# A hybrid encoder block on eight cores: the down projection in seven block products over a pair of token tiles

## What was changed

The down projection is done for both tiles of a pair at once, in groups of seven block products like gate/up: two tiles by two output blocks of 128, with the contraction over half of the FFN width (11 times two blocks). The first half runs between gate/up block 12 and the rest, the second half behind gate/up; its partial sums go to DRAM as float32 (`ffd`) and are loaded back as seeds of the second half. The second half of pair 1 stays plain (`dn_plain`, weights converted during pair 1's gate/up). Other down weights are loaded as float32 and cast by the transfer. VectorE also makes the block sums of the hidden activations (`hidden_sum`). Within a group the first product is copied to the bank that the next output continues (`cs`, `bs`), for gate/up too. x1 goes to the output tensor at once, and the feed-forward part is added to it by accumulating DMA stores (`add_to_y`, `add_last_to_y`), except for ten blocks of the last tile. Weight ring, temporaries and the place of the hidden activations are laid out anew; the conversion of plain gate/up weights and the store of the next norm factor are gone.

```diff
+def block_groups(p):
+    out = [("gu", p, q, part) for q in range(STD_P, 12) for part in range(2)]
+    out += [("dn", p, 0, c2) for c2 in range(8)]
+    out += [("gu", p, q, part) for q in range(12, 22) for part in range(2)]
+    if p == 0:
+        out += [("dn", p, 1, c2) for c2 in range(8)]
+    return out
...
# TensorE
-            def dn_tile(p, par, side):
-                for c2 in range(8):
...
-                        for e2 in range(2):
-                            group(bb[e2], lambda k: w[:, k - 16 * ch, e2 * 128:(e2 + 1) * 128], lambda k: ffa(par, k), ks,
+            def product(G, m, bank, lhs, row, start):
+                size = 8 if G[0] == "gu" else 11
+                group(bank, lambda k: lhs[:, k * 128:(k + 1) * 128], lambda k: operand(G, row, k), range(size),
+                      start=start, lax=not start).then_inc(*mm_bg.of((m,) + G))
...
+            def block_products(p, side):
...
+                    product(G, "m1", a, quad(G, 0), 0, True)
+                    pe.wait_ge(*vec_bg(("S1",) + G))
...
+                    product(G, "m5", b, wsum(G, 0), 32, True)
+                    if P:
+                        m4(P)
+                    pe.wait_ge(*(vec_bg if G[0] == "dn" and G[2] else act_bg)(("cs",) + G))
+                    pe.wait_ge(*vec_bg(("S2",) + G))
...
+                    product(G, "m6", a, wsum(G, 1), 40, False)
...
+                    product(G, "m2", c, quad(G, 1), 8, False)
+                    pe.wait_ge(*vec_bg(("bs",) + G))
...
+                    product(G, "m3", b, quad(G, 0), 24, False)
...
+                    product(G, "m7", a, quad(G, 2), 16, False)
+                    side(i)
...
+            def dn_plain(par):
+                for c2 in range(8):
+                    st = ("dp", 1, par, c2)
...
+                        for k in range(22):
...
# VectorE, second half of pair 0
+                            tt(bank(("c",) + G)[:], bank(("a",) + G)[:], dtemp(G, 0), ALU.add).then_inc(*vec_bg.of(("cs",) + G))
+                        ve.wait_ge(*vec_bg(("S4",) + G))
+                        tt(quad(G, 0), quad(G, 1), wsum(G, 1), ALU.subtract).then_inc(*vec_bg.of(("S3",) + G))
...
+                            for o in (1, 3):
+                                ve.wait_ge(*d_in[dslot(G, o)](G))
+                                tt(dtemp(G, o), dtemp(G, o), S5T[:], ALU.add).then_inc(*vec_bg.of((f"p{o}",) + G))
...
+                        tt(bank(("b",) + G)[:], bank(("a",) + G)[:], s5, ALU.add).then_inc(*vec_bg.of(("bs",) + G))
+                    if N:
+                        weight_sums(N, G)
...
+                    if P and P[0] == "dn" and P[2]:
+                        add_squares(P)
...
+                    if p == 0 and i >= 47:
+                        for n in range(4 * (i - 47), 4 * (i - 46)):
+                            next_operand(n)
...
# GpSimd queue
-                        convert(wd_bf[c][:, i * 2816:(i + 1) * 2816].rearrange("p (a b) -> p a b", b=1408),
-                                w_dn_d[c][:, i * 2816:(i + 1) * 2816].rearrange("p (a b) -> p a b", b=1408), i, ("wd", c, i))
+            def convert_down(n):
+                c, i = divmod(n, 4)
+                convert(wd_bf[c][:, i * 1408:(i + 1) * 1408], w_dn_d[1][c][:, i * 1408:(i + 1) * 1408], i, ("wd", c, i))
...
+            def add_last_to_y(par, i):
+                pool.wait_ge(*vec_tl(("sc", 1, par, i)))
+                pool.wait_ge(*x1_out[par][i // 2](("x1", 1)))
+                pool.dma_start(out=yT[2 + par][:, i, :], in_=ffl(par, i), accum_op=ALU.add).then_inc(
+                    *te_out[i].of(("y", par), 16))
...
+                if st[0] == "gu" and p == 1 and st[2] == 2 and st[3] < 38:
+                    convert_down(st[3] - 6)
...
# SyncE queue
-                            sp.dma_start(out=rsd[tp], in_=Tt[7][:]).then_inc(*rs_out[tp].of(tp, 16))
...
+                    if P and P[0] == "dn":
+                        store_ff(P, 2, (vec_bg if P[2] else act_bg)(("o2",) + P))
+                        store_ff(P, 3, vec_bg(("o3",) + P))
+                    if p == 0 and i < 32:
+                        load_chunk(i)
+                    if N and N[0] == "dn" and N[2]:
+                        load_ff(N)
+                    if p == 0 and 46 <= i < 54:
+                        for n in range(4 * (i - 46), 4 * (i - 45)):
+                            load_next_x(n)
+                    if G and G[0] == "dn":
+                        store_ff(G, 0, act_bg(("o0",) + G))
+                        store_ff(G, 1, act_bg(("o1",) + G))
```

More of the change, by code:

```diff
@@ L85, with plain_order, plain_unit @@
 CHAIN_PLAN, CHAIN_REST = chain_plan()
+def plain_order(par):
+    return [(q, e2) for q in ((0, 1, 2), (1, 2, 0))[par] for e2 in range(2)]
+def plain_unit(p, par, q, part):
+    return ("gu", p, par if q == 0 else 0, 2 * q + part)
+def block_groups(p):
[5 more added lines that the diff above has]
+    return out
@@ L88, in weight_plan, with turn @@
+GROUPS = [block_groups(p) for p in range(2)]
+LU, LD = 4096, 5632
+SUMS = 3 * LD
+WRING = SUMS + 4096
 def weight_plan():
-    stages = []
+    loads = []
+    def turn(slots, keys, size):
+        for i, key in enumerate(keys):
+            loads.append((key, size * slots[i % len(slots)], size))
     for p in range(2):
[L93 to L100, removed]
-            for c2 in range(8):
-                stages += [("dn", p, h, c2, ch) for ch in range(3)]
@@ L103, in weight_plan @@
[L103 to L113, removed]
+        turn((3, 0, 1, 2), [("in", p, j, half) for j in range(8) for half in range(2)], LU)
+        turn((3, 0, 1, 2), [("out", p, h, i) for h in range(2) for i in range(8)], LU)
@@ new lines, in weight_plan @@
+        turn((3, 0, 1, 2, 3, 0, 1, 2), [("gu", p, 0, u) for u in range(6)] + [("gu", p, 1, u) for u in range(2)], LU)
+        turn((3, 0, 1, 2), [("gu", p, 2, u) for u in range(6, 24)], LU)
+        turn((1, 2, 0), [("dn", p, 0, c2) for c2 in range(8)], LD)
+        turn((0, 1, 2, 3), [("gu", p, 2, u) for u in range(24, 44)], LU)
+        if p == 0:
+            turn((0, 1, 2), [("dn", p, 1, c2) for c2 in range(8)], LD)
+        else:
+            turn((0, 1, 2), [("dp", p, h, c2) for h in range(2) for c2 in range(8)], LD)
@@ L116, in build_program @@
+    place, before, there = {}, {}, []
+    for key, lo, size in loads:
+        place[key] = lo
+        before[key] = [k for k, a, b in there if a < lo + size and lo < b]
+        there = [(k, a, b) for k, a, b in there if k not in before[key]] + [(key, lo, lo + size)]
+    return [key for key, _, _ in loads], place, before
 def build_program():
-    nc = bass.Bass("TRN2", target_bir_lowering=False)
+    nc = bass.Bass("TRN2", target_bir_lowering=False, dynamic_dma_scratch_size=8192)
     xt = nc.dram_tensor("xt", [NTILE, 128, KC, TT], F32, kind="ExternalInput").ap()
@@ L138, in build_program @@
         XG = sb("XG", [128, 56, TT], BF16)
[L139 to L142, removed]
+        FF = sb("FF", [128, 2 * FC, TT], BF16)
+        WR = sb("WR", [128, WRING], BF16)
+        Tt = [sb(f"tt{i}", [128, TT], F32) for i in range(14)]
         consts = sb("constsb", [128, NCONST], F32)
@@ L249, in build_program, with cols256, gq, unit_of @@
-        GROUPS = [(k, q) for q in range(STD_P, 22) for k in ("g", "u")]
-        NG = len(GROUPS)
+        stages, place, before = weight_plan()
+        def cols256(st):
+            return WR[:, place[st]:place[st] + LU].rearrange("p (k n) -> p k n", n=256)
+        def gq(st, m, k):
+            o = place[st] + (2 * m + k // 8) * 1024 + (k % 8) * 128
+            return WR[:, o:o + 128]
+        def landed(st):
+            return unit_in[place[st]](st)
+        def unit_of(G):
+            return ("gu", G[1], 2, 2 * G[2] + G[3]) if G[0] == "gu" else G
@@ new lines, in build_program, with dtemp, dslot, sqd @@
+        DT = ((2, 3, 4, 13), (0, 1, 5, 6))
+        DR = DT[0] + DT[1]
+        S5T = Tt[10]
+        ACC = (Tt[11], Tt[12])
+        TS = (2, 3, 9, 10)
+        RS = [f32v(FF[:, 84 + 2 * i:86 + 2 * i, :]) for i in range(2)]
+        EC = [f32v(FF[:, 70 + 2 * i:72 + 2 * i, :]) for i in range(3)]
+        def dtemp(G, o):
+            return Tt[DT[G[3] % 2][o]][:]
+        def dslot(G, o):
+            return 4 * (G[3] % 2) + o
+        def sqd(G, o):
+            return half(7 + o, G[3] % 2) if o < 2 else half(9, o - 2)
@@ L251, in build_program, with ffl @@
+        def ffl(par, i):
+            if par == 0 or i < 12:
+                return f32v(XG[:, 32 * par + 2 * i:32 * par + 2 * i + 2, :])
+            lo = (70, 72, 74, 84)[i - 12]
+            return f32v(FF[:, lo:lo + 2, :])
         GT = (0, 1, 2, 3, 4, 5, 6, 9)
-        gt_of, gt_before = {}, {}
+        gt_of, gt_old = {}, {}
         def plan_temps():
-            ring = []
             for p in range(2):
[L257 to L270, removed]
+                for qs in (range(STD_P, 12), range(12, 22)):
+                    ring = []
```

(222 more changed lines are left out.)

853 lines of the change are left out of this document (368 added, 485 removed).

## The program it belongs to

```python
def reference(x, ...):                       # x (2, 8192, 2048) float32
    h = rms_norm(x, ln_mix_pre)
    gate_b, gate_c, u, v = split(h @ w_in)                  # 2048 -> 4 x 1024
    y_conv = head_norm(gate_b * short_conv_causal(gate_c * u, conv_w))
    y_pool = group_norm(multiscale_pool_causal(v) @ pool_w) * pool_scale
    x = x + rms_norm(concat(y_conv, y_pool) @ w_out, ln_mix_post)
    hf = rms_norm(x, ln_ffn_pre)
    ff = (silu(hf @ w_gate) * (hf @ w_up)) @ w_down         # 2048 -> 5632 -> 2048
    return x + rms_norm(ff, ln_ffn_post)
```

## Baseline

| | |
|---|---|
| time, median of 3 runs | 2583.52 us (2578.93 to 2592.4) |
| profiled execution | 2579.95 us, span 2578.4 us |
| spans of the 8 cores | 2559.1 to 2578.4 us |
| TensorE busy | 2462.6 us (96%), 11,576 matmuls |
| VectorE / ScalarE / GpSimd busy | 1067.2 / 638.2 / 164.3 us |
| DMA | 398.76 MB, mean 155 GB/s |
| granted TensorE clock, mean of a core | 0.981 to 0.986 |

### One profiled run, no edit

The page is one execution under the profiler, slowest core; times in us unless marked ns, Lnnn a source line. Parts: engine busy times, 40 slices in busy tenths (PEclk is TensorE's granted clock), DMA queues, the critical chain, the costliest instruction groups (busy, mean ns, idle before and its releaser), DMA issues.

```text
span 2578.4 us, 33719 instructions; the slowest of 8 cores (2559.1 to 2578.4 us)
## 1 busy us (share of the span) xinstructions
PE 2462.6 (96%) x11576; PEld 1108.1 (43%) x11576; DVE 1067.2 (41%) x1613; ACT 638.2 (25%) x1188; POOL 164.3 (6%) x312
## 2 busy tenths in 40 slices
PE   5899999999988999999999999999999999999995
PEld 2344444443433344444444444444444444444442
DVE  4545437444443444112225653474554554400213
ACT  2333334122222222111113333441222222111110
POOL 0000000000000000110000000000000000000000
PEclk9999999999998999999999999999999999999998
DMA  9879468999998993998874634655544545344762
GB/s 214 154 109 137 135 213 175 174 144 150 148 147 128 150 146 66 264 227 274 271 190 99 164 66 163 228 210 109 91 82 89 91 82 89 104 148 164 263 232 94
DMA packets 75782, 398.76 MB, mean 155 GB/s; under 512 B 8352, under 2 KB 10656, under 8 KB 45984
## 3 DMA queue, kind: packets, MB, share of 16 engines
q0 software_dynamic: 44800, 303.06, 57.0%
q1 hardware_dynamic: 30816, 93.55, 11.6%
HBM read 527.12 MB, written 71.83 MB: 232 GB/s over the span
## 4 chain that ended last, share of the span: by engine, by line
PE 81%; DMA 12%; DVE 3%; issue 1%; ACT 1%; SPq 0%; DVEq 0%; ACTq 0%; POOLq 0%
PE bank L298 74%; DMA tt<-xt 10%; PE bank L427 6%; DVE XG L865 2%; DMA F<-xt 2%; PE bank L303 1%; DMA rsd<-tt 1%; ACT tt L564 1%; DMA unit<-wd_bf 0%; DVE F L862 0%; DVE unit L862 0%; PE bank L347 0%; DVE XG L862 0%; SPq L1306 0%; DVE F L865 0%
## 5 line engine op out<-in xcount | busy, mean ns | idle before, releaser
L298 PE MATMUL bank<-XG,unit 128*128 128x512 bf16 x6960 | 1540.0, 382 | 41.7 <-ACT tt L567 36.8
L298 PEld LDWEIGHTS bank<-XG,unit 128*128 128x128 bf16 x6960 | 684.1, 98 | 881.3 <-issue 76.5
L298 PE MATMUL bank<-F,unit 128*128 128x512 bf16 x3072 | 668.9, 379 | 4.4 <-DMA unit<-wd_bf 4.4
L298 PEld LDWEIGHTS bank<-F,unit 128*128 128x128 bf16 x3072 | 300.4, 98 | 367.4 <-issue 5.3
L862 DVE TENSOR_TENSOR tt<-tt 128x512 f32<-128x512 f32 (+1 forms) x120 | 83.0, 692 | 523.7 <-ACT tt L564 509.1
L862 DVE TENSOR_TENSOR bank<-bank,tt 128x512 f32<-128x512 f32 x152 | 106.3, 700 | 402.7 <-PE bank L298 397.9
L564 ACT ACTIVATE tt<-bank 128x512 bf16<-128x512 f32 (+1 forms) x160 | 95.1, 596 | 620.6 <-PE bank L298 615.8
L567 ACT ACTIVATE tt<-bank 128x512 f32<-128x512 f32 x228 | 133.7, 595 | 369.6 <-PE bank L298 347.9
L862 DVE TENSOR_TENSOR unit<-unit 128x1024 bf16<-128x1024 bf16 x304 | 196.2, 686 | 10.0 <-PE bank L298 1.4
L427 PE MATMUL bank<-XG,unit 128*128 128x512 bf16 x768 | 177.2, 386 | 5.1 <-DVE XG L865 5.1
L862 DVE TENSOR_TENSOR F<-bank,tt 128x512 bf16<-128x512 f32 x138 | 95.3, 692 | 132.2 <-PE bank L427 58.1
(11 more groups left out here) (67 smaller groups left out, 760.7 us busy)
## 6 DMA issues: line engine op xcount, KB each, us to landing
unit<-wst_gu POOLq DMA_DIRECT2D x88, 1024.0 KB, 11.0
unit<-wd_bf POOLq DMA_DIRECT2D x64, 1024.0 KB, 7.2
unit<-wst_in POOLq DMA_DIRECT2D x32, 1024.0 KB, 11.2
unit<-wo_bf POOLq DMA_DIRECT2D x32, 1024.0 KB, 6.0
unit<-wd_bf POOLq DMA_DIRECT2D x32, 768.0 KB, 8.0
wd_bf<-wst_dn POOLq DMA_DIRECT2D x32, 704.0 KB, 20.9
F<-xt SPq DMA_DIRECT2D x32, 512.0 KB, 9.7
tt<-xt SPq DMA_DIRECT2D x64, 256.0 KB, 13.4
```

The source lines that it names most:

```text
L298: last = pe.matmul(bank[:, lo:lo + ncols], lhsT=lhs(k), rhs=rhs(k), start=start and n == 0, stop=stop and n == len(ks) - 1, skip_group_che ...
```

## Timing with the edit

The kernel now needs 0.55% less time.

The changed kernel takes 2569.09 us (median of 20 runs) against 2583.62 us: ratio 0.9945, 95% interval 0.9935 to 0.9955. The forecast was 2523 us.

What follows compares the result with a forecast made beforehand. The prediction took TensorE to bound the kernel. From 2583.5 us it subtracted 57 us for matmuls and 27 us for waits and added 24 us of charges, giving 2523 us, range 2497 to 2560.

Steps and rivals of the forecast that it cites:

- 264 matmuls fewer are 57 us.: Down projection: three of four half-width passes become seven-product groups, removing 264 matmuls at 0.215 us, 57 us off the path.
- 27 us of waits in pair 0's gate/up come back.: Pair 0's gate/up: less down-weight conversion and no norm-factor store and reload shorten waits for the next x; 27 us gained.
- The second down half costs 15 us, its transfers being about saturated.: Pair 0's second down half: float32 weights, partial sums and x, 3 MB per 16.6 us group, about saturate DMA; 15 us charged.
- VectorE, which the forecast put at 14 us of each group of 16.6 us: Pair 0's second down half: VectorE has some 14 us of work per 16.6 us group, a weight sum taking 940 ns.
- 9 us for the changes between stages and the accumulating stores at the end.: Stage changes and the end of the kernel: 9 us charged for the transitions and the accumulating stores.
- The strongest case against the forecast, 5 us of waiting in each of 24 groups: New down groups fail to hide chains of sums, loads and stores: 120 us cost, about 2618 us; slower given 0.07.

## Review

### Why the prediction was wrong

The direction was right: faster, by 0.55%. The size was not: 2523 us were forecast, and the range from 2497 us ended at 2560 us, below the 2569 us that came. The step that failed is a term put at nothing without a reason: the input projections of both pairs were taken as unchanged. They lose 26.4 and 37.4 us, and pair 1's output projection 7.8 us, 71.6 us in all, and this is the main cause. Moving eight weight conversions and the accumulating stores within one queue, with all arithmetic and all bytes kept, brought the kernel to 2520 us, 49 us less (39 to 59), and in its profile 63 of the 71.6 us were gone.

That this kernel lies near the forecast of 2523 us is luck and confirms no sum: the matmuls and waits removed gave 30 us more than forecast, the second down half cost 14 us more, and some 13 us of pair 1's input projection stayed lost.

Point by point:

- **"264 matmuls fewer are 57 us."** Right. The new groups run at 0.215 us a matmul (622 in 134 us), as the old ones did. Pair 1's gate/up and down, where little else changed, is 19.8 us shorter; its 88 matmuls are 18.9 us.
- **"27 us of waits in pair 0's gate/up come back."** The waits went, and the size was too small. ScalarE's wait for the next x fell from 85.7 to 5.3 us. In the kernel before, pair 0's gate/up and down lasted 832.3 us for 3,584 matmuls (16 of the next stage with them), which are 771 us at 0.215: 62 us of waiting and lower clock. In the changed kernel it is 4 us outside of the second down half. So about 57 us came back. I had counted a part of the waits that the profile lists by name, 36.8 us, and not the slow matmuls that follow a wait: in the kernel before, the granted clock was 0.87 from 720 to 800 us. That the conversions of the down weights made x late is argued, not shown: no run put them back alone.
- **"The second down half costs 15 us, its transfers being about saturated."** Right in kind, too small: from the half's 23rd matmul to the 16th of pair 1, 610 matmuls, it took 160.1 us, and at 0.215 us they are 131.2 us: 28.9 us more. The SyncE queue, which stands at a load of x while stores and loads of partial sums wait behind it, looked like the cause. It was not: with eight landing buffers for x instead of three the half took 156.2 instead of 156.8 us, and the stores of partial sums landed in 14.4 us instead of 4.4. With 6 MB less of x on top, and all instructions of the engines kept, it took 131.7 us. So the bytes are the limit, as the forecast had it; VectorE, which the forecast put at 14 us of each group of 16.6 us, was busy for 92 of 160 us. Whether fewer bytes alone would do it with three buffers was not tried. The Trainium skill, page "DMA: Bandwidth & Descriptors", section "Issuing engines are not separate DMA queues", says that transfers started by different engines end on the same 16 DMA engines and interleave there. The trace agrees: the same 1,408 KB load of down weights, started by GpSimd, landed in a median of 10.8 us in the first half (DMA share 0.64) and 12.6 us in the second (0.82), where SyncE moves x and the partial sums.
- **"9 us for the changes between stages and the accumulating stores at the end."** Near: the end grew by 4.7 us. The accumulating stores of pair 0, which run in pair 1's input projection, were not in it.
- **What the sum left out.** I summed over the stages that the change is about, and took the others as unchanged. The same diff took the input weights from five slots (buffers of the weight ring) to four, moved the conversions of the output weights (bfloat16 copies made in DRAM by DMA) so that six of eight stand between two loads (before: two of eight), and put 32 accumulating stores into the queue that loads weights. For pair 0's input stage that is the whole effect, for pair 1's all but some 13 us, and it was there to be read.

How the input stages lose. In pair 0 the GpSimd queue has nothing to issue until a slot is released, and the DMA idles (share 0.01 from 118 to 148 us). Then four loads and four conversions go out in 24 us. They land one after another, about 8 us apart, so each conversion delays every load behind it: the third load, issued at 163.6 us, landed 27.7 us later, and TensorE, which waited for it, went on at 191.57 us. TensorE waited 21.5 us for input weights in this stage, and the mean granted clock from 178 to 208 us, where the first two of these waits lie, was 0.85, which is some of the time at 1.2 in place of 2.4 GHz. With the conversions issued behind the loads of a burst, loads landed in a median of 10.1 instead of 23.5 us, and the stage ended at 298.6 instead of 330.2 us. A fifth slot alone did the same (299.7 us). So neither part is the cause by itself; the loss is their meeting.

In pair 1 the transfers were not the limit; the order was. The GpSimd queue stood 204 us at accumulating stores, whose operand VectorE scales at the end of a step, and the loads of weights stood behind them, though their slots were free: two loads at a time went out right behind a store. With the stores one step later, nothing else changed, TensorE's waits for weights fell from 27.4 to 3.5 us, pair 1's input projection from 275.0 to 251.2 us, and the kernel to 2538 us. Some 13 us of that stage's loss remain open: with the stores later they lie in its first 40 us, where the mean granted clock is 0.89 and then 0.77 in stretches of 20 us. That trace shows ScalarE there waiting 22.1 us for the last stores of partial sums to land, and TensorE then waiting 5.4 us for ScalarE; no run isolated this.

The strongest case against the forecast, 5 us of waiting in each of 24 groups, did not come as such: the 16 groups of the two first halves show no wait of TensorE, and the eight of the second half lost 28.9 us, 3.6 us each.

### What to carry to other kernels

When a change re-lays buffers and queues, go through every stage that uses them and write down, for each transfer, what it now stands behind and how long before its use it can be issued. Stages whose arithmetic is untouched can lose nearly as much as the changed ones gain (here 71.6 of 86 us). Before unblocking a queue, ask whether its transfers are short of issue time or of bandwidth: here landing times rose from 4.4 to 14.4 us when the issue was unblocked, the time stayed, and fewer bytes were what helped.

### What the runs showed of the hardware

The landing time of one and the same transfer depends on what stands ahead of it on its queue: a 1 MB load with a cast landed in a median of 10.1 us with the conversions behind the burst and in 23.5 us with one conversion behind each load, where the eight transfers of a burst landed in order, about 8 us apart. A sum over the weights of 128x1408 took VectorE 887 ns, less than the 940 ns that scaling from 1024 columns gave:

```profile
L976 DVE TENSOR_TENSOR WR<-WR 128x1408 bf16<-128x1408 bf16 x96 | 83.2, 887 | 28.5 <-PE bank L365 25.5 <-DVE WR L976 0.5
```
